# Digit by digit on 128 partitions, or eight at a time on 8: how a decode step picks its 256 best keys

## The chip, the cores and the metric

The kernel runs on one core of a Trainium2 chip. The metric is the time of one execution in microseconds of the device, as a median over several runs, against the kernel as it stood. TensorE does the matrix products and transposes, VectorE (DVE) and ScalarE (ACT) the work on elements, GpSimd (POOL) issues the gathers from the paged caches, SyncE (SP) the loads of weights.

## What is computed

A step of a two-layer decoder trunk for two groups that share weights: a prompt of 256 rows, and eight samples of one new token each, with 1024 cached tokens. Layer 0 runs differential attention (A) and an indexer-sparse attention (B). In B every sample scores its 1025 keys with a small indexer and attends only to the 256 best:

```python
sc = relu(einsum('bqhd,bkd->bqhk', qi, ki) * IDX_DIM ** -0.5)       # four indexer heads
score = einsum('bqh,bqhk->bqk', wi * IDX_HEADS ** -0.5, sc)         # (8, 1, 1025) for the samples
_, sel = lax.top_k(score, 256)
ks, vs = fetch_k(sel), fetch_v(sel)
p = softmax(einsum('bqhd,bqkd->bhqk', q, ks) * HEAD_DIM ** -0.5)
```

The kernel does not gather the 256 keys: it computes B's scores for all 1025 and adds -1e30 to those that are not among the 256. All arithmetic is in float32.

## The kernel before, in words

One list, `ORDER`, is written out by hand in `even_order` and `odd_order`: events such as `("rows", 0, i, t)` (project chunk i of the input projection for prompt tile t) or `("compress", 0, r)` (one step of the 32 of a block compression). Each engine walks through the list and issues its own part of each event, in that order. So all engines follow one order; where one of them is late, those that need its result wait at a semaphore. On VectorE every instruction waits for the one ahead of it.

In layer 0 the list goes through gaps 0 to 15 (input projection, prompt attention), gaps 16 to 31 (two `compress` steps in each, with what is left of the prompt's attention beside them), then eight events `("cache", 1, b)` (TensorE turns the cached rows of sample b by eight transposes, ScalarE copies them out), then sixteen pairs of `compress` steps for the other half. Beside these runs A's decode attention: `score_a` (VectorE multiplies and sums a gathered 128x2048 tile, L2331 and L2334), `peak`, `shift`, `exp_sum`, `sums`, and `a_values` (L1312 and L1320, on tiles that POOL gathers at L811 once their buffer is free).

The top 256 goes so. `index_sum` (three events, gaps 12 to 14) sums the four heads by a matmul onto 8 partitions, one per sample, and VectorE copies 1025 columns into `work`. `top` takes the eight largest (MAX8, L2164) and overwrites them by -3e38 (MATCH_REPLACE8, L2166); 32 such rounds are spread over the list: two in gaps 17 and 19, two in gaps 30 and 31, seven in the `cache` events, 21 in the second compression. `kept` turns what was overwritten into the mask, and `own_mask` and `mask_keys` spread it onto 128 partitions by matmuls that add to B's scores.

Other names: `work` and much else lies in the buffer `KC`; PSUM is split into rings, and `O` and `DB` have one bank each, so whoever fills them waits until the last user has read it. `gelu` is VectorE's part of the compression's activation (L1905 to L1909).

Of the kernel before, what the change touches and what calls it, by code (L numbers as in the profile page):

```python
# [15 lines left out]
I32 = mybir.dt.int32  # L16
ALU = mybir.AluOpType
# [56 lines left out]

def constants():
    c = np.zeros((128, N_CONST), np.float32)

    def put(name, a):
        at, n = CONST[name]
        c[:a.shape[0], at:at + n] = a  # L80
# [37 lines left out]
    put("bm128", grouped.T)  # L118
    return c
# [87 lines left out]
def even_order():  # L207
# [5 lines left out]
    def product():  # L213
# [12 lines left out]
            12: [("index_sum", 0)], 13: [("index_sum", 1)], 14: [("index_sum", 2), ("top_mask",)]}  # L226
# [5 lines left out]
    for gap in range(16):  # L232
# [19 lines left out]
        if gap in tops:  # L252
            order.append(("top_prompt", tops[gap]))
        order += gaps.get(gap, [])

    first = {16: [("combine", 7), ("output", 6), ("prep", 0, 4), ("prep", 0, 5)] + product() + [("gated", 0, LAST[0])],
             17: [("query", "b"), ("probs", 7), ("top", 1)],
             18: [("own", "b"), ("output", 7)] + product(), 19: [("top", 1)],
# [3 lines left out]
             27: [("output", 10), ("probs", 11), ("peak", "a")], 28: [("peaks", "a"), ("output", 11)],  # L262
             29: [("shift", "a")], 30: [("exp_sum", "a"), ("top", 1)], 31: [("sums", "a"), ("top", 1)]}
# [15 lines left out]
    tops = [2] * 5 + [1, 1, 0] + [2] * 4 + [1]  # L279
    for i in range(16):  # L280
# [7 lines left out]
        order += ([("top", tops[i])] if i < len(tops) and tops[i] else []) + ([values.pop(0)] if values else [])  # L288
        order += side.get(i, []) if i not in (2, 4) else []
    assert not keys  # L290
# [7 lines left out]
    assert sum(e[1] for e in order if e[0] == "top") == TOPK_S // 8  # L298
# [89 lines left out]
def build(nc, ins, outs):  # L388
    ctx = ExitStack()
    with ctx:  # L390
# [36 lines left out]
        work = KC[0:8, 512:1537]  # L427
# [11 lines left out]
        kept_keys = SM[:, :, :].rearrange("p a c -> p (a c)")[0:8, 512:1536]  # L439
# [398 lines left out]
        def _(pe):  # L838
# [352 lines left out]
            def index_sum(part):  # L1191
# [3 lines left out]
                n = 512 if part < 2 else 1  # L1195
                mm(DB.filling[0:8, 0:n], small[:, 16:24], IR[:, part * 512:part * 512 + n],
                   start=True, stop=True).then_inc(DB.full, 1)

            def own_mask():
                pe.wait_ge(sem("kept"), 1)  # L1200
                pe.wait_ge(O.free, O.claim())
                mm(O.filling[:, 0:1], C("e128", 8), small[0:8, 50:51], start=True, stop=True).then_inc(O.full, 1)
# [1519 lines left out]
```

## Time and profile before

| | us |
|---|---|
| median of 3 runs | 826.94 (823.4, 826.94, 831.84) |
| the profiled execution | 828.67 |
| its span in the trace | 826.9 |
| TensorE busy | 755.6 |
| VectorE busy | 426.0 |
| ScalarE busy | 241.2 |
| POOL busy | 164.6 |

Engines work beside one another, so busy times don't add up. A row of the timeline gives the start, the length, the engine, the line of the kernel and what was written from what; in brackets how long the engine sat idle ahead of it and who ended that. TensorE's f32 matmul shows as two records.

### The profile page before, as it was taken

The page shows a single profiled execution, that of the slowest core. Times are in us where ns is not written, and L with a number is a line of the kernel's source. Part 1 is how long each engine was busy: PE and PEld are TensorE (multiplying, and loading weights), DVE is VectorE, ACT ScalarE, POOL GpSimd, SP SyncE. Part 2 cuts the span into 40 slices and gives each one's busy share as a digit, 9 for nine tenths or more (in the row PEclk, how much of TensorE's full clock was granted, in tenths as well). Part 3 has the DMA queues.
Part 4 walks back from the last instruction along what each step waited for, and adds up shares of the span by engine and source line. Part 5 has one row for each costly group of instructions (what it writes and reads, how often), then busy time and mean ns, then how long its engine had stood idle before and what let it go on. Part 6 is the DMA issues. An engine that isn't in the chain of part 4 may idle for free.

```text
span 826.9 us, 12677 instructions
## 1 busy us (share of the span) xinstructions
PE 755.6 (91%) x4874; PEld 404.9 (49%) x4874; DVE 426.0 (52%) x958; ACT 241.2 (29%) x601; POOL 164.6 (20%) x202
## 2 busy tenths in 40 slices
PE   6789999999898899999999998899899799999896
PEld 4456555444454334434454554555464455564543
DVE  2203598999968989645253243323654425421214
ACT  5324333222214101122254323333320233242222
POOL 0332412011330233430101022511131001001000
PEclk9999999999999799999999999999998999999899
DMA  8656668889896678796695394777779967856901
GB/s 287 206 203 220 242 244 320 309 307 376 281 321 209 228 245 299 229 340 247 218 321 183 126 405 166 282 265 273 262 248 386 377 252 284 304 173 258 356 1 54
DMA packets 67829, 213.08 MB, mean 258 GB/s; under 512 B 5056, under 2 KB 28785, under 8 KB 61881
## 3 DMA queue, kind: packets, MB, share of 16 engines
q0 software_dynamic: 20320, 142.55, 47.1%
q1 hardware_dynamic: 47288, 69.62, 24.0%
q8 instruction: 39, 0.64, 0.3%
q14 instruction: 22, 0.17, 0.1%
q10 hardware_dynamic: 160, 0.11, 0.0%
HBM read 206.22 MB, written 64.68 MB: 328 GB/s over the span
## 4 chain that ended last, share of the span: by engine, by line
PE 64%; DVE 17%; DMA 7%; ACT 5%; issue 5%; another core or an unknown queue 1%; POOL 0%; DVEq 0%; ACTq 0%; SPq 0%
PE psum L914 28%; PE psum L980 10%; PE psum L844 7%; PE psum L925 4%; DMA ring<-in_w_in_odd 4%; DVE SA L2334 3%; PE psum L1069 2%; DVE ring L2331 2%; PE psum L895 2%; DMA ring<-in_cache_a_v,index_a 2%; PE psum L1035 2%; PE psum L1320 2%; PE psum L1165 1%; ACT Z L1463 1%
## 5 line engine op out<-in xcount | busy, mean ns | idle before, releaser
L914 PE MATMUL psum<-ring,XB 128*128 128x512 f32 (+3 forms) x760 | 329.3, 587 | 4.1 <-DMA ring<-in_w_in_odd 3.3
L914 PEld LDWEIGHTS psum<-ring,XB 128*128 128x128 f32 x760 | 144.4, 195 | 161.3 <-issue 153.8
L980 PE MATMUL psum<-Z,ring 128*128 128x512 f32 x256 | 119.7, 613 | 2.1 <-issue 1.2
L1892 DVE TENSOR_TENSOR RT<-Z,const 128x128 f32<-128x128 f32 (+6 forms) x43 | 11.5, 267 | 145.1 <-ACT Z L1553 112.5
L980 PEld LDWEIGHTS psum<-Z,ring 128*128 128x128 f32 x256 | 47.2, 193 | 61.9 <-issue 60.8
L1553 ACT ACTIVATE Z<-psum,stat 128x512 f32<-128x512 f32 (+3 forms) x38 | 24.1, 635 | 179.6 <-PE psum L914 172.4
L925 PE MATMUL psum<-ring,XB 128*8 128x128 f32 (+3 forms) x1664 | 49.9, 267 | 4.7 <-issue 3.1
L925 PEld LDWEIGHTS psum<-ring,XB 128*8 128x8 f32 x1664 | 41.6, 89 | 23.0 <-issue 22.0
L1717 ACT ACTIVATE SM<-SM,stat 128x128 f32<-128x128 f32 (+4 forms) x56 | 26.9, 480 | 72.5 <-DVE stat L2081 71.4
L1463 ACT COPY NW<-psum 128x512 f32<-128x512 f32 (+1 forms) x56 | 32.7, 584 | 47.9 <-PE psum L844 41.6
L2164 DVE MAX8 small<-KC 8x8 f32<-8x1025 f32 x32 | 38.9, 1217 | 1.6
L2166 DVE MATCH_REPLACE8 KC<-small,KC 8x1025 f32<-8x1025 f32 x32 | 38.4, 1200 | 0.0
L844 PE MATMUL psum<-const,Z 128*128 128x128 f32 (+4 forms) x220 | 31.2, 276 | 7.4 <-DVEq L2453 3.9
L1575 ACT COPY Z<-psum 8x128 f32<-8x128 f32 (+3 forms) x104 | 26.2, 252 | 36.4 <-PE psum L925 24.0
L844 PE MATMUL psum<-const,ring 128*128 128x128 f32 (+1 forms) x192 | 29.4, 296 | 7.9 <-ACT Z L1463 4.0
L895 PE MATMUL psum<-ring,XB 128*128 128x512 f32 (+1 forms) x72 | 32.2, 597 | 2.6 <-DMA ring<-in_w_in_even 1.6
L844 PEld LDWEIGHTS psum<-const,Z 128*128 128x128 f32 (+4 forms) x220 | 23.9, 144 | 20.6 <-issue 10.6
L1069 PE MATMUL psum<-Z,PT 128*128 128x128 f32 x168 | 26.5, 297 | 6.1 <-issue 2.5
L844 PEld LDWEIGHTS psum<-const,ring 128*128 128x128 f32 (+1 forms) x192 | 21.9, 144 | 18.9 <-issue 13.7
L1463 ACT COPY PT<-psum 128x256 f32<-128x256 f32 (+4 forms) x34 | 15.2, 447 | 53.0 <-PE psum L844 51.9
L1069 PEld LDWEIGHTS psum<-Z,PT 128*128 128x128 f32 x168 | 22.7, 202 | 15.9 <-issue 12.5
L811 POOL DMA_INDIRECT ring<-in_cache_a_k,index_a x11 | 10.7, 974 | 82.3 <-DVE SA L2334 73.8
(347 smaller groups left out, 902.0 us busy)
## 6 DMA issues: line engine op xcount, KB each, us to landing
ring<-in_w_in_odd SPq DMA_DIRECT2D x9, 2048.0 KB, 13.2
ring<-in_w_in_even SPq DMA_DIRECT2D x6, 2048.0 KB
ring<-in_cmp_w SPq DMA_DIRECT2D x4, 2048.0 KB
ring<-in_w_in_odd SPq DMA_DIRECT2D x8, 1024.0 KB
out_s_d_k<-in_state_d_k POOLq DMA_DIRECT2D x8, 1022.0 KB
out_s_d_v<-in_state_d_v POOLq DMA_DIRECT2D x8, 1022.0 KB
Z<-in_cmp_w POOLq DMA_DIRECT2D x5, 1024.0 KB, 8.0
ring<-in_state_d_v POOLq DMA_DIRECT2D x5, 1024.0 KB, 7.6
```

The lines of the kernel that those rows point to most:

```text
L844: return nc.tensor.transpose(out, in_, C("ident", n)[:, 0:n])
L895: mm(P.filling[:, 0:n], xT[:, k, t * 128:(t + 1) * 128], w[:, k * n:(k + 1) * n], start=k == 0, stop=False)
L914: last = mm(out[:, 0:n], xT[:, k, t * 128:(t + 1) * 128], w[:, k * n:(k + 1) * n], start=k == 0, stop=k == KT - 1)
L925: last = mm(out[32 * g:32 * g + 8, 0:q], xTs[:, k, :], w[:, k * n + g * q:k * n + (g + 1) * q], start=k == 0, stop=k == KT - 1)
L980: last = mm(out[:, h * 512:(h + 1) * 512], w[:, (r % 16) * CH + h * 128:(r % 16) * CH + h * 128 + 128], rowsT[:, at:at + 512], start=r == ...
L1069: last = mm(out[:, m * HD:(m + 1) * HD], PT[0:u["kw"], i * 128:(i + 1) * 128], u["v"][m][k], start=k == 0, stop=k == u["kt"] - 1)
L1463: copy(dst, src).then_inc(T.free, 1)
L1575: copy(z[0:8, g * q:(g + 1) * q], P.reading[32 * g:32 * g + 8, 0:q]).then_inc(s, 1)
L1717: act(x, x, ACT.Exp, scale=-1.0, bias=stat[:, (n % 2) * 4 + m:(n % 2) * 4 + m + 1], accum_out=stat[:, 64 + (n % 4) * 4 + m:65 + (n % 4) * ...
L2164: V.max(w8, x).then_inc(step, 1)
L2166: V.match_replace(x, w8, x, -BIG).then_inc(step, 1)
L2334: V.tensor_reduce(SA[:, at:at + 32], ap(slot[:, 0:1], [64, 32], [1, 64]), AX.X, add).then_inc(sem("scored"), 1)
```

## The change

The scores now come out of `index_sum` on 128 partitions: partition p holds 64 of the 1024 keys (segment p // 8) of sample p % 8, with the new token's key as a 65th column that counts in the last segment alone. `index_sum` is one event: twenty matmuls with 32 columns of weights each, then twelve VectorE instructions that split each float into a high and a low 16-bit half and make both order-preserving. Then the 256th largest value is found as a threshold, digit by digit: for the high half six digits (up to 7 candidates each), for the low half six, and four more on the rank of the key, which settles ties. For each digit VectorE makes the candidates, compares the 65 values with each of them, and sums (three instructions, up to 455 elements); a matmul with the 0/1 matrix `same8` sums the counts over the 16 segments of a sample; VectorE turns the totals into the next threshold (two instructions). There are 17 `select` events, one in each of gaps 28 to 31, one in each of the eight `cache` events, and one in each of the first five pairs of the second compression. `kept` writes the mask for 128 partitions, and `own_mask` and `mask_keys` use an enlarged 0/1 matrix. 346 more columns of constants are loaded at the start.

```diff
+DIGITS = tuple((phase, n, width) for phase, digits in
+               enumerate((((7, 8192), (7, 1024), (7, 128), (7, 16), (7, 2), (1, 1)),) * 2
+                         + (((4, 256), (7, 32), (7, 4), (3, 1)),)) for n, width in digits)
...
-             27: [("output", 10), ("probs", 11), ("peak", "a")], 28: [("peaks", "a"), ("output", 11)],
-             29: [("shift", "a")], 30: [("exp_sum", "a"), ("top", 1)], 31: [("sums", "a"), ("top", 1)]}
+             27: [("output", 10), ("probs", 11), ("peak", "a")], 28: [("peaks", "a"), ("output", 11)] + select(),
+             29: [("shift", "a")] + select(), 30: [("exp_sum", "a")] + select(), 31: [("sums", "a")] + select()}
...
         order += [("cache", 1, b)] + ([("hid_out", 0, b // 2 - 1)] if b in (2, 4) else [])
-        order += ([("new_probs", "a")] if b == 2 else [("gelu", 0, 0)] if b == 5 else []) + ([("top", 1)] if b else [])
+        order += ([("new_probs", "a")] if b == 2 else [("gelu", 0, 0)] if b == 5 else []) + select()
         order += [values.pop(0)] if b in (6, 7) else []
...
# TensorE
+            def select(i):
+
+                if i:
+                    n = DIGITS[i - 1][1]
+                    pe.wait_ge(sem("counted"), i)
+                    pe.wait_ge(O.free, O.claim())
+                    mm(O.filling[:, 0:n], CK("same8"), counts[:, 0:n], start=True, stop=True).then_inc(O.full, 1)
...
# VectorE
-            def top(n):
-                take_largest(work, n, small[0:8, 52:60])
+            def select(i):
+
+                t = level_of[:, i % 2 * 8:i % 2 * 8 + 1]
+                if i:
+                    _, n, width = DIGITS[i - 1]
+                    last = level_of[:, (i - 1) % 2 * 8:(i - 1) % 2 * 8 + 8]
+                    eng.wait_ge(O.full, O.arrive())
+                    ts(last[:, 1:1 + n], O.reading[:, 0:n], float(TOPK_S), float(width), ALU.is_ge, mul)\
+                        .then_inc(O.free, 1)
+                    wait_own(O.free)
+                    V.tensor_reduce(t, last[:, 0:1 + n], AX.X, add).then_inc(step, 1)
+                    wait_own(step)
+                if i == len(DIGITS):
+                    return
+                phase, n, width = DIGITS[i]
+                if i and phase > DIGITS[i - 1][0]:
+                    scale, below = ((65536.0, low), (4096.0, CK("rank")))[phase - 1]
+                    ts(high, high, t, scale, sub, mul).then_inc(step, 1)
+                    wait_own(step)
+                    tt(high, high, below, add).then_inc(step, 1)
+                    wait_own(step)
+                    V.memset(t, 0.0).then_inc(step, 1)
+                    wait_own(step)
+                ts(cand[:, 0:n], CK("digit")[:, 0:n], float(width), t, mul, add).then_inc(step, 1)
+                wait_own(step)
+                tt(ap(above[:, 0:1], [65, n], [1, 65]), ap(high[:, 0:1], [0, n], [1, 65]),
+                   ap(cand[:, 0:1], [1, n], [0, 65]), ALU.is_ge).then_inc(step, 1)
+                wait_own(step)
+                V.tensor_reduce(counts[:, 0:n], ap(above[:, 0:1], [65, n], [1, 65]), AX.X, add)\
+                    .then_inc(sem("counted"), 1)
+                wait_own(sem("counted"))
```

The order of instructions changes at three places that matter below. Rows are one engine's instructions in its order, with the line of the kernel they stand in; a name and a shape are what is written, then the sources.

VectorE in gap 12, ahead: the prompt's own top rounds (L2164, L2166), the copy of 512 score columns, then the softmax of the prompt's attention (L2092, L2094).

```order
L2164 MAX stat<-BM 128x8
L2166 MATCH_REPLACE BM<-stat,BM 128x128
L2235 COPY KC<-psum 8x512
L2092 RECIPROCAL stat<-stat 128x2
L2094 TENSOR_SCALAR stat<-stat,lam 128x1
```

The same place now; of the twelve instructions the first seven are shown.

```order
L2222 MATCH_REPLACE BM<-stat,BM 128x128
L2325 TENSOR_SCALAR KC<-psum 128x65
L2328 CAST KC<-KC 128x65
L2330 CAST KC<-KC 128x65
L2332 TENSOR_SCALAR KC<-KC 128x65
L2335 TENSOR_SCALAR KC<-KC 128x65
L2337 TENSOR_TENSOR KC<-KC 128x65
L2339 TENSOR_TENSOR KC<-KC 128x65
```

What stands behind them, the softmax of the prompt's attention, has moved back by eleven instructions, while the copies of gaps 13 and 14 are gone.

VectorE at the end of gap 31, before: `sums` of A with its writing of the probabilities into `PD`, then the round of gap 31.

```order
L2402 TENSOR_TENSOR SA<-SA,dec 128x520
L2405 TENSOR_TENSOR SA<-SA 128x260
L2410 TENSOR_TENSOR PD<-SA,const 128x2048
L2164 MAX small<-KC 8x8
L2166 MATCH_REPLACE KC<-small,KC 8x1025
```

The same place now, with one `select` whole: the first row reads the matmul's totals from PSUM.

```order
L2518 TENSOR_TENSOR PD<-SA,const 128x2048
L2246 TENSOR_SCALAR KC<-psum 128x7
L2249 TENSOR_REDUCE KC<-KC 128x1
L2262 TENSOR_SCALAR KC<-KC 128x7
L2264 TENSOR_TENSOR KC<-KC 128x455
L2267 TENSOR_REDUCE KC<-KC 128x7
```

Two instructions that need no other engine have become five, of which the first needs a matmul.

TensorE from `sums` (L1299) through the first `cache` events, before: L844 is the transpose, L1305 is `new_probs`.

```order
L1299 MATMUL psum<-dec,const 128x8
L980 MATMUL psum<-Z,ring 128x512 x4
L844 MATMUL psum<-const,XB 128x128 x16
L844 MATMUL psum<-const,ring 128x128 x8
L1305 MATMUL psum<-SA,const 8x4
```

TensorE now, from the second `cache` event to the third: L887 is the transpose, L1361 `new_probs`, L1253 the matmul of a `select`.

```order
L887 MATMUL psum<-const,XB 128x128 x8
L1253 MATMUL psum<-KC 128x7
L887 MATMUL psum<-const,ring 128x128 x8
L1361 MATMUL psum<-SA,const 8x4
L1253 MATMUL psum<-KC 128x1
```

The transposes of one sample after another followed each other directly; now a matmul that waits for VectorE's counts stands behind each eight of them.

## Rows read from the trace of the kernel before

**Rows 1.** Stretches: PE, PEld, DVE, ACT, POOL busy, granted clock, DMA share, GB/s.

```profile
188.00:210.00 22.00, 20.02 (x75) 9.49 (x75) 21.27 (x22) 3.43 (x11) 4.61 (x6) 1.00 1.00 384
...
262.00:266.00 4.00, 2.63 (x21) 1.82 (x19) 3.75 (x7) 3.56 (x8) 0.94 (x1) 1.00 1.13 368
...
270.00:274.00 4.00, 4.00 (x12) 0.58 (x12) 3.88 (x5) 0.59 (x1) 0.00 (x0) 0.50 0.51 209
...
300.00:320.00 20.00, 20.00 (x81) 7.45 (x80) 18.88 (x33) 1.60 (x4) 8.67 (x9) 1.00 0.64 215
```

**Rows 2.** Groups of the page: the rounds; busy us, mean ns of one.

```profile
L2164 DVE MAX8 small<-KC 8x8 f32<-8x1025 f32 x32 | 38.9, 1217 | 1.6
L2166 DVE MATCH_REPLACE8 KC<-small,KC 8x1025 f32<-8x1025 f32 x32 | 38.4, 1200 | 0.0
```

**Rows 3.** Timeline of VectorE, gaps 12 to 20.

```profile
161.39 0.68 DVE L2235 COPY KC<-psum 8x512 f32<-8x512 f32 x1
...
199.85 1.22 DVE L2164 MAX8 small<-KC 8x8 f32<-8x1025 f32 x1
...
210.15 0.29 DVE L2081 CUSTOM_DVE_ANT_0 SM<-psum,BM 128x128 f32<-128x128 f32 x1
```

**Rows 4.** Timeline of TensorE, gaps 14 to 24: where it waited.

```profile
173.66 0.44 PE L844 MATMUL psum<-const,SM 128*128 128x128 f32 x2 [0.67 <-DVE SM L2098]
...
211.96 0.44 PE L844 MATMUL psum<-const,SM 128*128 128x128 f32 x2 [2.40 <-ACT SM L1717]
...
226.09 3.67 PE L980 MATMUL psum<-Z,ring 128*128 128x512 f32 x8 [0.88 <-ACT Z L1653]
```

**Rows 5.** Groups of VectorE, shapes kept apart: small operations on 128 partitions.

```profile
L1896 DVE TENSOR_TENSOR Z<-Z,RT 128x64 f32<-128x64 f32 x20 | 4.5, 225 | 0.7
...
L2362 DVE TENSOR_REDUCE dec<-SA 128x4 f32<-128x92 f32 x1 | 0.3, 311 | 0.0
...
L2254 DVE TENSOR_REDUCE stat<-KC 128x1 f32<-128x513 f32 x1 | 0.7, 686 | 0.0
...
L2261 DVE TENSOR_SCALAR PN<-const,KC 128x8 f32<-128x8 f32 x2 | 0.5, 232 | 0.1
...
L2116 DVE TENSOR_TENSOR stat<-stat,Z 128x4 f32<-128x4 f32 x2 | 0.3, 164 | 0.1
```

**Rows 6.** Timeline of VectorE, `sums` of A to `gelu`.

```profile
254.80 0.21 DVE L2395 RECIPROCAL dec<-psum 128x8 f32<-128x8 f32 x1 [2.02 <-PE psum L1299]
...
255.25 0.70 DVE L2402 TENSOR_TENSOR SA<-SA,dec 128x520 f32<-128x520 f32 x1
...
256.56 2.29 DVE L2410 TENSOR_TENSOR PD<-SA,const 128x2048 f32<-128x2048 f32 x1
...
272.02 1.23 DVE L1905 TENSOR_TENSOR XB<-XB 128x1024 f32<-128x1024 f32 x1
273.28 0.69 DVE L1907 TENSOR_SCALAR XB<-XB 128x1024 f32<-128x1024 f32 x1
```

**Rows 7.** Timeline of TensorE, `sums` of A to the second compression.

```profile
254.41 0.28 PE L1299 MATMUL psum<-dec,const 128*128 128x8 f32 x2
...
270.10 1.91 PE L1312 MATMUL psum<-Z,PNT 8*32 8x512 f32 x2
...
284.57 1.06 PE L1320 MATMUL psum<-ring,PD 128*32 128x512 f32 x8 [2.63 <-DMA ring<-in_cache_a_v,index_a]
285.57 5.40 PE L980 MATMUL psum<-Z,ring 128*128 128x512 f32 x8
...
291.89 3.70 PE L980 MATMUL psum<-Z,ring 128*128 128x512 f32 x8
```

**Rows 8.** Timeline of POOL: the gather that waits for TensorE's use of its buffer.

```profile
274.18 1.87 POOL L811 DMA_INDIRECT ring<-in_cache_a_v,index_a  x1 [5.80 <-PE psum L1320]
```

**Rows 9.** VectorE, then TensorE: an idle TensorE takes a result of VectorE.

```profile
376.32 0.15 DVE L2240 TENSOR_TENSOR small<-small,psum 128x1 f32<-128x1 f32 x1
...
376.63 1.09 PE L1207 MATMUL psum<-SM,const 8*128 8x512 f32 x2 [1.10 <-DVE small L2240]
```

More of the change, by code:

```diff
@@ L118, in constants @@
     put("bm128", grouped.T)
+    put("rank", L - 64 * (p[:, None] // 8) - np.arange(65)[None])
+    put("e128r", grouped[p % 8])
+    put("segment", p[:, None] // 8 == np.arange(SEGS)[None])
+    put("same8", p[:, None] % 8 == p[None] % 8)
+    put("digit", np.broadcast_to(np.arange(1, 8), (128, 7)))
+    put("own_cap", np.where(p[:, None] // 8 == SEGS - 1, BIG, -131072.0))
+    put("own_row", p[:, None] // 8 == SEGS - 1)
     return c
@@ L287, in even_order @@
         order += side[i] if i in (2, 4) else []
-        order += ([("top", tops[i])] if i < len(tops) and tops[i] else []) + ([values.pop(0)] if values else [])
+        order += select() + ([values.pop(0)] if values else [])
         order += side.get(i, []) if i not in (2, 4) else []
-    assert not keys
+    assert not keys and not selects
     order += [("gelu", 1, 0), ("out_rows", 0, 0, 0), ("turn", "b"), ("open_out", 0, 0, 1, 4), ("turn_new", "b"), ("taken", 0, 0),
@@ L426, in build, with CK @@
         posr = KC[0:64, 0:128]
-        work = KC[0:8, 512:1537]
+        found, at = {}, 512
+        for name, n in (("high", 65), ("low", 65), ("above", 7 * 65), ("spread_w", 56), ("level", 16), ("cand", 8),
+                        ("counts", 8), ("consts", N_SELECT)):
+            found[name] = KC[:, at:at + n]
+            at += n
+        above, spread_w, level_of, cand, counts = (found[k] for k in ("above", "spread_w", "level", "cand", "counts"))
+        high, low = found["high"], found["low"]
+        def CK(name):
+            first, n = SELECT[name]
+            return found["consts"][:, first - N_CONST:first - N_CONST + n]
         peak_rows = KC[0:8, 0:128]
@@ L2191, in kept @@
+                wait_own(step)
+                tt(small[:, 50:51], low[:, 64:65], CK("own_row"), mul).then_inc(sem("kept"), 1)
                 wait_own(sem("kept"))
@@ L2207, in head_weights @@
                 wait_own(O.free)
[L2208 removed]
+                ts(spread_w[:, 24:32], C("bm128"), small[:, 10:11], None, mul).then_inc(step, 1)
                 wait_own(step)
@@ L2230, in keys, with index_sum @@
                     wait_own(DB.free)
-            def index_sum(part):
-                n = 512 if part < 2 else 1
+            def index_sum():
                 eng.wait_ge(DB.full, DB.arrive())
-                V.tensor_copy(work[:, part * 512:part * 512 + n], DB.reading[0:8, 0:n]).then_inc(DB.free, 1)
+                eng.wait_ge(sem("select_in"), 16)
+                raw, change, negative = above[:, 0:65], above[:, 65:130], above[:, 130:195]
+                ts(raw, DB.reading[:, 0:65], 0.0, None, add).then_inc(DB.free, 1)
                 wait_own(DB.free)
+                bits = raw.bitcast(U16)
+                V.tensor_copy(low, ap(bits[:, 0:1], [2, 65])).then_inc(step, 1)
+                wait_own(step)
+                V.tensor_copy(high, ap(bits[:, 1:2], [2, 65])).then_inc(step, 1)
+                wait_own(step)
+                ts(negative, high, 32768.0, None, ALU.is_ge).then_inc(step, 1)
+                wait_own(step)
+                for half, top in ((high, 32767.0), (low, 65535.0)):
+                    ts(change, half, -2.0, top, mul, add).then_inc(step, 1)
+                    wait_own(step)
+                    tt(change, change, negative, mul).then_inc(step, 1)
+                    wait_own(step)
+                    tt(half, half, change, add).then_inc(step, 1)
+                    wait_own(step)
+                ts(high[:, 64:65], high[:, 64:65], CK("own_cap"), None, ALU.min).then_inc(step, 1)
+                wait_own(step)
+                V.memset(level_of[:, 0:1], -32768.0).then_inc(step, 1)
+                wait_own(step)
             def own_mask():
```

60 lines of the change are left out of this document (40 added, 20 removed).

## The prediction

> **What bounds the kernel now.** I read the busy times first, then the chain of waits, then stretches, then the timelines of three engines around each place that the edit touches. TensorE is busy for 755.6 of 826.9 us, VectorE for 426.0: the removed rounds are expensive on an engine that is not the bound on average. What an edit on VectorE is worth depends on the stretch, and there are three kinds here.
>
> Up to about 226 us VectorE sets the pace: from 188 to 210 us it is busy 21.27 of 22 us while TensorE has holes [rows 1], and TensorE's waits end on VectorE's results or on ScalarE's that follow them: 0.67, 2.40 and 0.88 us [rows 4]. In the second compression TensorE is full (20.00 of 20) although VectorE is busy 18.88 with rounds [rows 1]; nothing waits for VectorE there, and what ends TensorE's waits is a gather, 2.63 us at 284.57 [rows 7]. In between, in the `cache` events, TensorE turns a sample, ScalarE copies it, and VectorE works through rounds that nobody waits for: TensorE is busy 2.63 of 4 us [rows 1].
>
> **The change, part by part.** The 32 rounds cost 38.9 + 38.4 = 77.3 us [rows 2]. Only two of them, those of gaps 17 and 19, lie in the first stretch. The first starts at 199.85 [rows 3]; at 1.22 + 1.20 us and a little between instructions two rounds take 5.1 us off VectorE ahead of the softmax at 210.15 [rows 3]. The other 30 are hidden behind TensorE, so taking them away gives nothing by itself.
>
> Against these stands the new `index_sum`, in the same stretch. Twelve small instructions, most on 128x65: 0.225 us each by the 128x64 operation [rows 5] and 0.03 between them, 3.0 us in all, for three copies of which the first took 0.68 [rows 3]; the second has its size, the third one element (0.15 by [rows 9]): 1.6 us with gaps. So VectorE is 1.4 us late from gap 14 on and, once the rounds are gone, 5.1 - 1.4 = 3.7 us early. TensorE follows the first of these: it already waits there (the 0.67) [rows 4], so it comes 1.4 us late to gap 16. Then its wait of 2.40 vanishes, of which 1.0 is left as a gain, and of the 0.88 about half (ScalarE's copy still has to follow a matmul). Gain 1.5 us. From both sides: 3.3 (2.40 + 0.88, if `index_sum` costs nothing in the end), and a loss of 1.4, if TensorE doesn't win back what the conversion costs. I take 1.5, worked out from the waits. On TensorE `index_sum` streams as many columns as before (16 x 64 and four against 1025), where it waits for VectorE anyway: nothing; without that cover a fraction of a us.
>
> Now the digits. One digit with seven candidates is on VectorE: read the totals from PSUM, 0.23 (128x8, [rows 5]); sum eight values, 0.16 by the small operation, up to 0.31 by the reduction of 92 [rows 5]; make candidates, 0.23; compare 455 elements, 0.63, since 128x520 takes 0.70 [rows 6] and 128x64 0.225, about 1.04 ns an element; sum 455, 0.63, from 0.686 for 513 [rows 5]; five gaps of 0.03, as between 273.25 and 273.28 [rows 6]. That is 2.03 us. A digit of one candidate takes 1.22, one that also opens a new phase 2.74. All 16 come to about 30 us instead of 77.
>
> But each digit also crosses to TensorE and back. VectorE's result at 376.47 starts an idle TensorE at 376.63, 0.16 [rows 9]; two records of a matmul with eight columns take 0.28 from 254.41 [rows 7]; VectorE reads that sum at 254.80, 0.11 later [rows 6]. So 0.55 us a hop, and a digit takes 2.6 us if TensorE is at once there. The matmul stands in TensorE's order, and behind it are queued the transposes of the next sample, `a_values` and the compression. Whether this holds TensorE up depends on what TensorE has between two digits.
>
> In gaps 28 to 31 and in the second compression that is four matmuls, eight records, 3.70 us at 291.89 [rows 7]: more than 2.6. No stall; VectorE's `exp_sum` comes a good us later, still ahead of the matmul that needs it. There each digit costs its matmul alone: nine of them at 0.12 (what the pair takes of a pipelined TensorE) make 1.1 us; at the full 0.28, 2.5.
>
> In the `cache` events the step is shorter. From the `sums` matmul at 254.41, by way of the four matmuls of gap 31 (3.7), to `a_values` at 270.10 [rows 7], seven of them fit into some 12 us, 1.7 each: less than 2.6. Here the digits decide. VectorE ends `sums` at 256.56 + 2.29 = 258.85 [rows 6], before that it can't begin digit 3. Up to the matmul of `select` 10, the last ahead of `a_values`, lie in a row: digits 3, 4, 7, 8 and 9 (5 x 2.03), digit 5 (1.22), digit 6 with the new phase (2.74), `new_probs` (0.2), `gelu` in front of digit 9 (1.23 + 0.69 + 1.23 and gaps, 3.25, [rows 6]), six hops at 0.55 (five digits, and one more since `new_probs` uses the same bank `O`), and 0.16 into the last matmul. The sum is 21.0 us; the matmul starts at 279.9 instead of `a_values` at 270.10: **9.8 us late**. From both sides: at 0.15 for each small instruction and 0.25 a hop, 18.1, so 6.9 late; at 0.31 for each small reduction and 0.8 a hop, 23.6, so 12.4 late.
>
> This is passed on in full. The gather that TensorE next waits for was issued at 274.18 [rows 8], after `a_values` had freed its buffer; with `a_values` 9.8 us later POOL issues it 9.8 us later too, and all gathers and state copies behind it in POOL's queue. The 2.63 us wait is no cushion, then; if the gathers land faster it is one, of at most 2.6.
>
> The rest: `kept` writes 128x1024 in place of 8x1024, while VectorE waits for TensorE; `own_mask` and `mask_keys` have the same columns; the load of 177 KB of constants precedes its use by over 100 us. All nothing; the load at most half a us of the first transfers' bandwidth.
>
> Sum: -1.5 + 9.8 + 1.1 = +9.4 us. The profiled execution took 828.67, which gives 838; it lies 1.7 above the median of 826.94. Against the median: **836 us**, 1.1% slower.
>
> **The rivals.** *The digits stay hidden* (not slower). If a digit and its hop fit into the step of a `cache` event, 1.7 us, TensorE finds each count ready, and the change costs its nine matmuls and wins 1.5: 826.5. Against it: two instructions of 455 elements alone take 1.26 [rows 5, 6], and `gelu` stands among them.
>
> *The freed time of VectorE comes back.* 77 - 30 us lie free; if a stretch bound by VectorE shortens by what it is relieved of, without my loss, that is 2.40 + 0.88 = 3.3 us: 823.6. More would need waits on VectorE which the rows of the compression don't show [rows 1]. The Trainium skill has a rule for it (Trainium Kernel Development and Optimization, Best Practices: always tile to 128 partitions). It speaks for this edit, and the busy time should obey it; taken as a statement on the end, with 47 us off the path, it would give 780. The trace does not bear this out, as TensorE is full beside the rounds.
>
> *A slower clock after the stalls.* TensorE ran at 0.50 of full speed, 1.2 instead of 2.4 GHz, from 270 to 274 us, after it had been busy 2.63 of 4 us between 262 and 266 [rows 1]; two steps of the compression took 5.40 instead of 3.70 at 285.57 [rows 7]. Longer stalls can keep it low while it works again: two more pairs at that price, doubled where all of a pair is slow, cost 3.4 to 7; with the hops slower as well, 841. The Trainium skill names the same (TensorE: Matmul & The Clock Gate, Part 1): a monitor passes half the pulses of the clock when the array has been too little busy. This trace agrees, with its 0.50.
>
> **How the numbers follow.** My forecast has a chance of 0.55, the hidden digits 0.13, the returned time 0.07, the clock 0.25. The forecast's own bounds: 6.9 - 3.3 + 0.6 = +4 less some of the cushion of 2.6, so 828; and 12.4 + 1.4 + 2.5 = +16, so 843. This takes in the clock, and leaves out the two fast cases, up to 0.2. One per cent, 8.3 us, is about what a measurement of this kernel can tell from no change: the bound is 835.2, and my sum lies just above. Slower by over 1%: 0.6 of the forecast's 0.55 and nine tenths of the clock's 0.25, 0.55. Faster by over 1%: 0.04 of the returned time's 0.07, if there is a wait on VectorE that I have not seen. Within 1%: the other 0.41.
>
> **What would show it.** In the changed kernel TensorE should wait for VectorE's counts five or six times among the `cache` events, one to two us each, and begin `a_values` some eight us later than at 270. The compare and the sum of 455 should read about 630 ns each. VectorE's busy time should fall by some 40 us, and in the second compression it should idle without TensorE becoming faster. The wait of 2.40 at `probs` should be gone. I am wrong if TensorE shows no waits on the counts, if `a_values` begins no later than before, or if a later transfer takes up the delay.

## The result, and the profile after

The changed kernel takes 838.12 us in the median (836.48 to 842.18, four runs), the kernel before 826.4 us beside it on the same chip (823.4 to 831.84, four runs). The record lists a fifth execution of the changed kernel, at 834.95 us, which the median leaves out. The ratio is 1.0132, with a 95% interval from 1.0073 to 1.0192: 1.3% slower, 6 to 16 us. Ratios here and below compare undisturbed (fast) executions alone, so they are not quotients of the medians beside them. The profiled execution of the changed kernel took 842.18 us, its span is 840.4. In the lines of the code everything has moved down: a transpose is L887 now (L844 before), a step of the compression L1023 (L980), `a_values` L1368 and L1376 (L1312 and L1320), the output projection L957 (L914), and the matmul of a `select` is L1253.

VectorE is relieved: 375.9 us busy against 426.0. TensorE's list of waits has a new first entry. The columns are the line that waited, who ended it, the sum, how often, and the longest:

```profile
PE psum L1253 <- DVE KC L2267: 7.3, 6, 3.0
PE psum L957 <- DMA ring<-in_w_in_odd: 6.5, 1, 6.5
...
PE psum L1376 <- DMA ring<-in_cache_a_v,index_a: 3.7, 2, 2.1
```

The first line is TensorE waiting for VectorE's counts. The stretches of [rows 1], now:

```profile
188.00:210.00 22.00, 19.93 (x81) 9.84 (x82) 19.84 (x26) 6.24 (x22) 5.58 (x8) 1.00 1.04 397
262.00:266.00 4.00, 2.91 (x14) 2.51 (x15) 1.77 (x7) 1.69 (x5) 0.00 (x0) 0.50 0.83 295
270.00:274.00 4.00, 3.68 (x17) 2.88 (x15) 3.03 (x8) 2.82 (x6) 0.00 (x0) 0.50 0.67 250
300.00:320.00 20.00, 20.00 (x74) 7.91 (x73) 9.88 (x39) 1.69 (x3) 7.57 (x8) 1.00 0.76 252
```

In the second compression (last row) VectorE has fallen from 18.88 to 9.88 of 20 us, and TensorE is full as before. In the `cache` events (second and third) TensorE now runs at a granted clock of 0.50, where at 262 to 266 us it had 1.00.

The timeline of TensorE around the three places of [rows 4], which are 175.82 (gap 14), 211.56 (`probs` in gap 21) and 224.89 (behind `own_a` in gap 24) now:

```profile
165.58 0.33 PE L887 MATMUL psum<-const,SM 128*128 128x128 f32 x1 [1.76 <-DVE SM L2154]
...
167.55 8.16 PE L957 MATMUL psum<-ring,XB 128*128 128x512 f32 x16
...
175.82 0.44 PE L887 MATMUL psum<-const,SM 128*128 128x128 f32 x2
176.19 0.49 PE L1078 MATMUL psum<-QK 64*128 64x128 f32 x4
176.61 7.13 PE L957 MATMUL psum<-ring,XB 128*128 128x512 f32 x16
...
211.56 0.38 PE L887 MATMUL psum<-const,SM 128*128 128x128 f32 x2
...
224.89 3.67 PE L1023 MATMUL psum<-Z,ring 128*128 128x512 f32 x8
```

The waits of 0.67, 2.40 and 0.88 are gone; in their place stands 1.76 us at gap 12, behind the twelve instructions of the conversion, and the sixteen matmuls of the input projection that follow take 8.16 us where the next sixteen take 7.13: the granted clock was 0.71 from 165 to 168 us and 0.79 from 168 to 172, and 1.00 in both stretches before. TensorE is 2.2 us late at gap 14 (175.82 against 173.66), and 1.2 us ahead at gap 24 (224.89 against 226.09).

TensorE in the `cache` events, `a_values`, the gather behind it, and the output projection of layer 0, which answer to [rows 7]:

```profile
260.14 0.39 PE L1253 MATMUL psum<-KC 128*128 128x7 f32 x2 [1.57 <-DVE KC L2267]
...
262.66 0.59 PE L1253 MATMUL psum<-KC 128*128 128x7 f32 x2 [1.20 <-DVE KC L2267]
...
265.62 0.56 PE L1253 MATMUL psum<-KC 128*128 128x1 f32 x2 [0.43 <-DVE PNT L2526]
...
268.89 0.60 PE L1253 MATMUL psum<-KC 128*128 128x7 f32 x2 [0.91 <-DVE KC L2267]
...
274.32 0.59 PE L1253 MATMUL psum<-KC 128*128 128x7 f32 x2 [0.32 <-DVE KC L2267]
...
279.68 0.59 PE L1253 MATMUL psum<-KC 128*128 128x7 f32 x2 [2.96 <-DVE KC L2267]
280.20 1.91 PE L1368 MATMUL psum<-Z,PNT 8*32 8x512 f32 x2
...
293.39 1.06 PE L1376 MATMUL psum<-ring,PD 128*32 128x512 f32 x8 [1.67 <-DMA ring<-in_cache_a_v,index_a]
...
391.67 1.10 PE L957 MATMUL psum<-ring,XB 128*128 128x512 f32 x2 [1.18 <-issue]
```

`a_values` starts at 280.20 instead of 270.10. All of that is VectorE's chain, as its timeline shows: one digit, the next one's first instruction, `gelu`, and the first instruction of the digit behind it.

```profile
260.64 0.17 DVE L2246 TENSOR_SCALAR KC<-psum 128x7 f32<-128x7 f32 x1 [0.55 <-PE psum L1253]
260.84 0.16 DVE L2249 TENSOR_REDUCE KC<-KC 128x1 f32<-128x8 f32 x1
261.04 0.23 DVE L2262 TENSOR_SCALAR KC<-KC 128x7 f32<-128x7 f32 x1
261.31 0.64 DVE L2264 TENSOR_TENSOR KC<-KC 128x455 f32<-128x455 f32 x1
261.98 0.63 DVE L2267 TENSOR_REDUCE KC<-KC 128x7 f32<-128x455 f32 x1
263.36 0.17 DVE L2246 TENSOR_SCALAR KC<-psum 128x7 f32<-128x7 f32 x1 [0.76 <-PE psum L1253]
...
274.30 1.23 DVE L1961 TENSOR_TENSOR XB<-XB 128x1024 f32<-128x1024 f32 x1
...
277.67 0.17 DVE L2246 TENSOR_SCALAR KC<-psum 128x7 f32<-128x7 f32 x1
```

A digit takes 1.97 us. The hop, from the end of VectorE's sum over TensorE's matmul to the start of VectorE's read of it, takes 0.55 at the full clock and 0.76 at half of it. VectorE has no other wait from 258.13, its first instruction of digit 3, but for `new_probs`: it works or it waits for a count, and TensorE waits for it in turn.

POOL's gather of [rows 8] now starts at 284.28, 10.1 us later than at 274.18:

```profile
284.28 0.94 POOL L854 DMA_INDIRECT ring<-in_cache_a_v,index_a  x1 [9.07 <-PE psum L1376]
```

### The profile page after: what moved, and what is told of

Read it like the earlier page. It is cut to its first block, busy times and chain, and to the rows that moved or that the text cites. A ratio compares the mean times of both kernels' runs of the same rounds, so it can differ in the third digit from the quotient of the medians.

```text
span 840.4 us, 12834 instructions
## 1 busy us (share of the span) xinstructions
PE 765.9 (91%) x4940; PEld 418.4 (50%) x4940; DVE 375.9 (45%) x959; ACT 240.9 (29%) x601; POOL 163.8 (19%) x202
## 4 chain that ended last, share of the span: by engine, by line
PE 69%; DVE 14%; DMA 7%; issue 5%; ACT 4%; another core or an unknown queue 1%; DVEq 0%; ACTq 0%; SPq 0%
PE psum L957 28%; PE psum L1023 12%; PE psum L887 8%; PE psum L968 4%; DMA ring<-in_w_in_odd 4%; PE psum L1112 3%; PE psum L938 3%; PE psum L1078 2%; DMA ring<-in_cache_a_v,index_a 2%; PE psum L1376 2%; DVE SA L2442 2%; DVE ring L2439 1%; PE psum L1208 1%; PE psum L1297 1%
## 5 line engine op out<-in xcount | busy, mean ns | idle before, releaser
L957 PE MATMUL psum<-ring,XB 128*128 128x512 f32 (+3 forms) x760 | 331.4, 590 | 7.6 <-DMA ring<-in_w_in_odd 6.5
L957 PEld LDWEIGHTS psum<-ring,XB 128*128 128x128 f32 x760 | 144.9, 196 | 165.5 <-issue 154.9
L1023 PE MATMUL psum<-Z,ring 128*128 128x512 f32 x256 | 116.8, 600 | 1.4 <-issue 1.2
L1948 DVE TENSOR_TENSOR RT<-Z,const 128x128 f32<-128x128 f32 (+6 forms) x43 | 11.5, 267 | 148.7 <-ACT Z L1609 124.7
L1023 PEld LDWEIGHTS psum<-Z,ring 128*128 128x128 f32 x256 | 46.5, 190 | 59.0 <-issue 58.0
L887 PE MATMUL psum<-const,Z 128*128 128x128 f32 (+4 forms) x220 | 31.1, 275 | 7.3 <-DVEq L2561 3.9
L887 PE MATMUL psum<-const,ring 128*128 128x128 f32 (+1 forms) x192 | 31.5, 311 | 3.6 <-ACT Z L1519 1.4
L887 PEld LDWEIGHTS psum<-const,Z 128*128 128x128 f32 (+4 forms) x220 | 23.9, 144 | 20.5 <-issue 11.6
L887 PEld LDWEIGHTS psum<-const,ring 128*128 128x128 f32 (+1 forms) x192 | 24.4, 156 | 14.3 <-issue 10.9
L1519 ACT COPY Z<-psum 128x512 f32<-128x512 f32 x33 | 19.3, 585 | 29.8 <-PE psum L887 28.4
L2439 DVE TENSOR_TENSOR ring<-ring,Z 128x2048 f32<-128x2048 f32 x11 | 25.2, 2292 | 0.5
```

Source lines behind the costliest of these rows:

```text
L887: return nc.tensor.transpose(out, in_, C("ident", n)[:, 0:n])
L957: last = mm(out[:, 0:n], xT[:, k, t * 128:(t + 1) * 128], w[:, k * n:(k + 1) * n], start=k == 0, stop=k == KT - 1)
L1023: last = mm(out[:, h * 512:(h + 1) * 512], w[:, (r % 16) * CH + h * 128:(r % 16) * CH + h * 128 + 128], rowsT[:, at:at + 512], start=r == ...
L1519: copy(dst, src).then_inc(T.free, 1)
L2439: tt(kv, kv, ap(queries[:, 0:1], [0, 4], [1, 512]), mul).then_inc(step, 1)
```

## The experiments

My theory: TensorE stands in VectorE's chain of digits among the `cache` events, and that alone makes the kernel slower. The rivals: the slower clock behind the stalls, and, for the other sign, VectorE's freed time. The table has the starts on TensorE of the compression step behind gap 24, of `a_values` and of the output projection of layer 0, all counted from the transpose that starts at 131.07 us in before, ahead of anything changed. A start in a trace is exact to a fraction of a microsecond, though it is that of one execution; the intervals of the ratios reach 0.3 to 0.65%, 2 to 5 us, to either side.

| kernel | gap 24 | `a_values` | projection | median us | ratio (95%) |
|---|---|---|---|---|---|
| before | 95.0 | 139.0 | 252.0 | 826.4 | |
| after | 93.9 | 149.2 | 260.7 | 838.12 | 1.0132 (1.0073 to 1.0192) |
| e1, no digit in the `cache` events | 93.7 | 137.9 | 246.6 | 823.76 | 0.9984 (0.9947 to 1.0021) |
| e2, no hop | 93.3 | 136.9 | 245.9 | 824.01 | 0.9979 (0.9951 to 1.0007) |
| e3, two rounds moved | 91.7 | 135.2 | 249.8 | 825.05 | 1.0001 (0.997 to 1.0033) |
| e4, `gelu` behind the digits | 93.5 | 146.1 | 258.2 | 834.66 | 1.0128 (1.0081 to 1.0176) |
| e5, e1 with a late conversion | 91.3 | 137.4 | 247.4 | 822.31 | 0.9937 (0.9907 to 0.9967) |
| e6, TensorE kept warm | 94.0 | 148.4 | 258.7 | 837.14 | 1.0129 (1.0064 to 1.0193) |
| e7, e1 with three matmuls | 93.4 | 138.9 | 254.9 | 827.8 | 0.9996 (0.9963 to 1.0029) |
| e8, e1 with a busy VectorE | 94.2 | 139.0 | 262.1 | 835.97 | 1.0116 (1.0072 to 1.016) |
| e9, before without 21 rounds | 96.0 | 139.5 | 249.2 | 826.97 | 1.0006 (0.997 to 1.0042) |
| e10, e5 with the conversion in a hole | 91.4 | 135.6 | 243.0 | 820.21 | 0.9934 (0.9899 to 0.997) |

Ratios are against runs of before on the same chip at the same time: 825.85 us in the median for e1 to e4, 827.39 for e5 to e8, 825.9 for e9 and e10.

**e1: no digit in the `cache` events.** The selects not taken there move into the pairs of the second compression.

```diff
-        order += ([("new_probs", "a")] if b == 2 else [("gelu", 0, 0)] if b == 5 else []) + select()
+        order += [("new_probs", "a")] if b == 2 else [("gelu", 0, 0)] if b == 5 else []
```

> The changed kernel, but no select in the eight cache events: digits 0 to 3 in gaps 28 to 31 as they are, the other 13 one in each of the first 13 pairs of the second compression. Theory (a digit with its hop is longer than a cache event, and TensorE waits for the counts): no wait on the counts, a_values begins at 269 to 270 us instead of 280.2, and the whole is within 3 us of the kernel before: 1.2 won in the first stretch, 16 matmuls at 0.12 to 0.28 lost. Rival (the change costs what its added instructions cost, wherever they stand): as slow as the changed kernel, 9 to 12 us over the kernel before.

The loss is gone: 823.76 us, and no wait of TensorE on a count. `a_values` comes 11.3 us earlier than in the changed kernel, with every digit, hop and matmul still there.

**e2: the digits where the change put them, without the crossing.** VectorE reads its own counts, and TensorE has no matmul for them; the sum over the 16 segments of a sample is left out.

```diff
-                    mm(O.filling[:, 0:n], CK("same8"), counts[:, 0:n], start=True, stop=True).then_inc(O.full, 1)
...
-                    ts(last[:, 1:1 + n], O.reading[:, 0:n], float(TOPK_S), float(width), ALU.is_ge, mul)\
...
+                    ts(last[:, 1:1 + n], counts[:, 0:n], float(TOPK_S), float(width), ALU.is_ge, mul)\
...
```

> The changed kernel with the hop left out: no matmul sums the counts over the 16 segments, VectorE makes the next threshold from its own partition's counts (so the mask is not the reference's); all VectorE instructions stay where they are. Theory (it is the crossing to TensorE that turns VectorE's work into a wait): 0 to 3 us faster than the kernel before, TensorE without waits in the cache events, although VectorE has the same work there. Rival (VectorE's work alone is too long in the cache events, and what follows it comes late): 5 us or more slower than the kernel before.

824.01 us: VectorE's own work for the digits, among the same `cache` events, costs nothing. It is TensorE's place in the chain that costs, not VectorE's work in it.

**e4: `gelu` behind the digits.** In the changed kernel, `("gelu", 0, 0)` stands behind the last `cache` event instead of the sixth.

```diff
-    order += [("gelu", 0, 1)]
+    order += [("gelu", 0, 0), ("gelu", 0, 1)]
```

> The changed kernel with gelu(0, 0), three VectorE instructions of 3.2 us, taken out from between digits 8 and 9 and put behind the last cache event. Theory (VectorE's work from the end of sums to digit 9 and the hops follow one another without slack): a_values begins 3.0 to 3.5 us earlier than in the changed kernel, at about 277, and the time falls by as much, 834 to 835.5. Rival (TensorE's low clock or ScalarE's copies set the pace in the cache events): no change.

The last digit's wait and `a_values` on TensorE:

```profile
275.81 0.59 PE L1253 MATMUL psum<-KC 128*128 128x7 f32 x2 [0.32 <-DVE KC L2267]
276.34 1.91 PE L1368 MATMUL psum<-Z,PNT 8*32 8x512 f32 x2
```

The wait of 2.96 has become 0.32, and `a_values` comes 3.1 us earlier than in the changed kernel (146.1 against 149.2), the length of `gelu`. The projection comes 2.5 us earlier. The time cannot confirm it: the medians stand 8.8 us above before's here and 11.7 in the changed kernel, but the ratios, 1.0128 and 1.0132, hardly differ, and both differences are within the intervals.

**e6: TensorE kept warm.** Three matmuls whose results are overwritten fill TensorE's waits.

```diff
+                    pe.wait_ge(O.free, O.claim())
+                    if 4 <= i <= 11:
+                        for _ in range(3):
+                            mm(O.filling[:, 0:128], CK("same8"), CK("same8"), start=True, stop=True)
                     pe.wait_ge(sem("counted"), i)
-                    pe.wait_ge(O.free, O.claim())
```

> The changed kernel; in the cache events TensorE does three matmuls of 128 columns into the bank O ahead of each wait for counts (select 4 to 11), whose results are overwritten. It is there to keep TensorE busy while it waits, so the granted clock should stay above the 0.60 of the stretch from 260 to 290 us. Theory: VectorE's chain sets the pace, so a_values comes at most 1 us earlier (hops of 0.55 in place of 0.76), and the transposes and a_values themselves save up to 2 us more: 835 to 838. Rival, the slower clock is what makes the stall: a_values 4 us or more earlier, 832 or less. If the extra matmuls stand in the way of the counts, TensorE's waits move onto them and a_values comes later.

The stretch of the `cache` events in the changed kernel, and then in this one:

```profile
260.00:290.00 30.00, 23.72 (x99) 15.60 (x100) 18.76 (x50) 11.16 (x20) 4.91 (x5) 0.60 0.51 177
```

```profile
260.00:290.00 30.00, 23.68 (x142) 16.34 (x143) 18.79 (x49) 11.17 (x20) 4.76 (x5) 0.89 0.55 188
...
276.67 0.94 PE L1254 MATMUL psum<-KC 128*128 128x128 f32 x6 [2.25 <-DVE KC L2249]
278.46 0.57 PE L1256 MATMUL psum<-KC 128*128 128x7 f32 x2 [0.86 <-DVE KC L2270]
278.96 1.91 PE L1371 MATMUL psum<-Z,PNT 8*32 8x512 f32 x2
```

The clock rose from 0.60 to 0.89, and `a_values` came 0.9 us earlier, not 4: the slower clock is not what makes the stall. It prices the clock's part of the chain, though, at about 1 us, the longer hops: at a clock of 1.00 those of the same seven-candidate digits took 0.55. The matmuls could not cover `gelu` (the 2.25), since they need the bank `O` that the digit behind `gelu` frees; the granted clock was 0.56 from 278 to 282, and `a_values` itself still ran at half speed (1.91). So e6 does not test one thing: `a_values` and the two groups of matmuls behind it, 5.8 us in the changed kernel and here, took 3.2 in e1 at the full clock. The profile of before paid these 2.6 as well. The time, 837.14, agrees with the theory's 835 to 838, although the granted clock over whole executions is back where before has it: 0.969 to 0.977 in e6, 0.964 to 0.987 in before beside it, 0.956 to 0.966 in the changed kernel.

**e3: the gain alone.** Before, with the two rounds of gaps 17 and 19 put into the second compression, and without digits or conversion.

```diff
-             17: [("query", "b"), ("probs", 7), ("top", 1)],
-             18: [("own", "b"), ("output", 7)] + product(), 19: [("top", 1)],
+             17: [("query", "b"), ("probs", 7)],
+             18: [("own", "b"), ("output", 7)] + product(),
...
-    tops = [2] * 5 + [1, 1, 0] + [2] * 4 + [1]
+    tops = [2] * 5 + [1, 1, 1] + [2] * 4 + [2]
```

> The kernel before, with only the two rounds of gaps 17 and 19 moved into the second compression (pairs 7 and 12). Theory (only these two of the 32 rounds lie on the path): TensorE's waits of 2.40 and 0.88 us at 212 and 226 go, 2 to 3.3 us faster than the kernel before. Rival (no round lies on the path): no change; rival (all rounds cost in proportion): the moved rounds cost the same where they are now, no change either, but with a wait for them in the second compression.

At gap 24 it is 3.4 us ahead, about the upper bound that the prediction gave for this term (3.3), and `a_values` is 3.8 us ahead. But the time is that of before. TensorE in the second compression has waits that before doesn't show or has shorter:

```profile
325.59 1.75 PE L999 MATMUL psum<-W,XB 128*63 128x128 f32 x7 [2.13 <-DVE Z L2489]
...
357.92 1.33 PE L844 MATMUL psum<-const,Z 128*128 128x128 f32 x8 [2.10 <-DVEq L2453]
```

Two more rounds in a stretch where VectorE was busy 18.88 of 20 us [rows 1] are no longer hidden: about 2.1 + 1.0 us come back (the second wait was 1.06 in before), and the first group of compression matmuls behind each wait takes 4.75 and 5.10 us instead of 3.70, 2.5 more, at a granted clock that fell to 0.50 from 325 to 330 us and to 0.79 from 360 to 365. My expectation missed this. So VectorE's slack there was small, which raised the question whether its freed time is worth something after all.

**e9: the freed time alone.** Before, with the 21 rounds of the second compression left out, so that the mask differs.

```diff
-        order += ([("top", tops[i])] if i < len(tops) and tops[i] else []) + ([values.pop(0)] if values else [])
+        order += [values.pop(0)] if values else []
```

> The kernel before without the 21 rounds of the second compression: what is left of the 256 best is then found by 11 rounds alone, so the mask differs. This takes 51 us from VectorE where TensorE is full, and touches nothing else. Theory: nothing waits for VectorE there, and the time is that of before: a ratio of 0.997 to 1.002, and the output projection of layer 0 begins 252 us (250 to 252) behind the transpose at 131.07, as in before. Rival: the freed time comes back in that stretch, as the version without digits in the cache events, which began the projection 246.6 behind it, seemed to show: 4 us less, a ratio of 0.995 or below.

826.97 us, a ratio of 1.0006: VectorE is busy 373.6 us instead of 426.0, and 52 us less of it give nothing in the time. The trace begins the projection 2.8 us earlier than that of before, but for another reason, which stands in the stretch of the `cache` events, `a_values`, and the first full pair:

```profile
260.00:290.00 30.00, 23.68 (x127) 11.01 (x126) 27.12 (x40) 13.83 (x24) 8.61 (x8) 1.00 0.80 288
...
271.34 1.04 PE L1311 MATMUL psum<-Z,PNT 8*32 8x512 f32 x2
...
284.04 3.70 PE L979 MATMUL psum<-Z,ring 128*128 128x512 f32 x8
```

From `a_values` to the first full pair it took 12.7 us, before 15.5 (270.10 to 285.57, [rows 7]), although up to `a_values` both kernels do the same: in this execution TensorE kept the clock of 1.00, in that of before it had 0.50 from 270 us [rows 1]. That pair itself then took 3.70 us where before's took 5.40 [rows 7]. The profiled execution of before so carries 2.8 + 1.7 = 4.5 us of half clock here that need not occur. The lead that e1 wins between `a_values` and the projection, 4.3 us, which I took for freed time, is no larger than this.

**e8: VectorE busy again.** e1 with 42 MAX8 on 8x585 in the second compression, none of which is used.

```diff
-        order += select() + ([values.pop(0)] if values else [])
+        order += select() + ([("load", loads[i])] if loads[i] else []) + ([values.pop(0)] if values else [])
...
+                    V.max(small[0:8, 52:60], KC[0:8, 512:1097]).then_inc(step, 1)
```

> The version without digits in the cache events, with 40 MAX8 on 8x585 in the second compression, where before had its 20 rounds; their results are not used. That gives VectorE back about what the change took from it there. Theory: nothing waits for VectorE in that stretch, so the time is that of the version without them, 823.8 (ratio 0.997 to 1.000), and the waits of TensorE are the same. Rival, VectorE's freed time came back there (that version began the output projection 5.4 us earlier than before): the projection begins 3 to 5 us later again, 826 to 828.

835.97 us: neither theory had that. The load, a group of the page, is 31.8 us:

```profile
L2230 DVE MAX8 small<-KC 8x8 f32<-8x585 f32 x42 | 31.8, 758 | 1.5
```

And the selects of the first pairs, on TensorE:

```profile
300.13 0.39 PE L1254 MATMUL psum<-KC 128*128 128x7 f32 x2 [2.83 <-DVE KC L2273]
...
305.41 0.39 PE L1254 MATMUL psum<-KC 128*128 128x7 f32 x2 [0.26 <-DVE KC L2273]
...
314.35 0.60 PE L1254 MATMUL psum<-KC 128*128 128x7 f32 x2 [3.92 <-DVE KC L2273]
```

It doesn't answer the question about before, as e9 does; it shows the loss a second time, in another place. In a pair of 4.75 us, four MAX8 (3.0), a digit (2.0) and the hop (0.55) don't fit, and TensorE waits for the counts: 7.0 us in three waits. Against e1 the time is 12 us longer in the median, 11 by the ratios.

**e7: the price of the matmul.** e1, where each `select` does its matmul three times.

```diff
+                    for _ in range(2):
+                        mm(O.filling[:, 0:n], CK("same8"), counts[:, 0:n], start=True, stop=True)
```

> The version without digits in the cache events, where every select does its matmul three times into the same place: 32 extra matmuls, all where TensorE is full. Theory: one costs 0.12 us there (a pair of the compression took 4.75 with a select and 4.63 without), so 32 cost 3.8 us, a pair grows by 0.24 to some 5.0, and the time by the same: 827.6, a ratio of 1.002. Rival: each costs the 0.28 of an idle pair of records, 9 us, 832.7, a ratio of 1.009.

The time, 827.8, is the theory's 827.6, but not for the theory's reason. Before beside it was slower too, so the ratio is 0.9996 where 1.002 was expected, and the trace gives another price. The pairs:

```profile
287.13 0.51 PE L1254 MATMUL psum<-KC 128*128 128x7 f32 x4
287.49 0.37 PE L1255 MATMUL psum<-KC 128*128 128x7 f32 x2
287.79 1.07 PE L1378 MATMUL psum<-QK,PD 128*32 128x512 f32 x8
...
292.98 1.06 PE L1378 MATMUL psum<-ring,PD 128*32 128x512 f32 x8
```

A pair takes 5.19 us (292.98 - 287.79) against 4.75 in e1, so the two extra matmuls cost 0.22 each, nearer to the 0.28 of an idle pair of records than to 0.12. What one `select` costs among other work is shown by the changed kernel itself, at the last one:

```profile
308.68 3.70 PE L1023 MATMUL psum<-Z,ring 128*128 128x512 f32 x8
312.22 0.28 PE L1253 MATMUL psum<-KC 128*128 128x3 f32 x2
...
313.43 3.70 PE L1023 MATMUL psum<-Z,ring 128*128 128x512 f32 x8
...
318.05 2.41 PE L1023 MATMUL psum<-Z,ring 128*128 128x512 f32 x5
```

With the `select` (128x3) a pair takes 4.75 us (313.43 - 308.68), without it 4.62 (318.05 - 313.43): 0.13. Why the first costs less than the ones repeated behind it was not tried further.

**e5 and e10: what the early stretch is worth.** In e5, on top of e1, VectorE at gap 12 only copies the totals out of PSUM, and the other eleven instructions of the conversion are an event `bits` in gap 28, ahead of the first digit; in e10 this event stands at the end of gap 24.

```diff
-             27: [("output", 10), ("probs", 11), ("peak", "a")], 28: [("peaks", "a"), ("output", 11)] + select(),
+             27: [("output", 10), ("probs", 11), ("peak", "a")], 28: [("peaks", "a"), ("output", 11), ("bits",)] + select(),
...
+                ts(above[:, 0:65], DB.reading[:, 0:65], 0.0, None, add).then_inc(DB.free, 1)
+                wait_own(DB.free)
+
+            def bits():
+
                 raw, change, negative = above[:, 0:65], above[:, 65:130], above[:, 130:195]
-                ts(raw, DB.reading[:, 0:65], 0.0, None, add).then_inc(DB.free, 1)
-                wait_own(DB.free)
...
```

> The version without digits in the cache events, with one more edit: at gap 12 VectorE only copies the 65 totals out of PSUM, and the eleven instructions that make them order-preserving stand at gap 28, ahead of the first digit. Theory: the conversion is what spends the gain of the two removed rounds in the stretch that VectorE sets. TensorE should be 3.3 us earlier than before behind gap 24 and at a_values (1.1 with the conversion at gap 12), and the time 2 us below that of the version without digits in the cache events: 821.5 to 822.5 beside a median of 825.85, a ratio of 0.995 to 0.996. Rival: the early lead runs into the gather that TensorE waits for behind a_values, and the time stays at 823.8, a ratio of 0.998. If the eleven instructions (2.6 us) delay exp_sum in gap 30, TensorE waits at sums and the lead is gone before a_values.

Gap 24 comes 2.4 us earlier than in e1, 3.7 earlier than in before. At `a_values` only 0.5 of it is left: the conversion makes the first digit late, and TensorE waits for it in gap 29.

```profile
245.88 0.39 PE L1253 MATMUL psum<-KC 128*128 128x7 f32 x2 [1.82 <-DVE KC L2267]
```

The time is 822.31, a ratio of 0.9937 as against the 0.995 to 0.996 expected.

> The version with the late conversion, its eleven instructions moved from gap 28 to the end of gap 24, where VectorE sat idle for 2.25 us in that version's trace. Theory: the wait of 1.82 us for the counts of the first digit goes, and a_values comes 1.5 us earlier than in that version, 135 to 136 us behind the transpose at 131 us (before: 139.0); the time falls by 1 us or so, to a ratio of 0.991 to 0.993. Rival: the eleven instructions hold up the reciprocal at 227.3 that the prompt's attention needs, TensorE waits there in place of gap 28, and the time stays at 0.994.

The wait is gone, and `a_values` stands at 135.6, 3.4 us ahead of before; the projection is 9.0 us ahead, of which 4.5 is before's half clock. The time is 820.21 us, 0.9934: below before by more than the interval, and not told apart from e5. A digit-by-digit selection that stays out of TensorE's short steps is thus faster than both kernels, by 0.7% against before.

## Where the prediction was right, and which of its steps missed

836 us was forecast, 838.12 measured, slower than before as forecast. The mechanism is the one named: e1 and e2 each remove TensorE's part in the chain, and each brings the time back to that of before or a little below. That the number came within 2.2 us is in part luck: the steps below that missed go both ways.

- **The early gain, -1.5.** Measured 1.1 at gap 24. The two rounds alone are worth 3.4 (e3), so the conversion costs 2.3, where 1.8 was allowed. The step that missed is where it lands: the whole conversion stands at gap 12, so TensorE waits 1.76 us there and loses 1.0 more on the matmuls behind it, at the lower clock, and winning back the 0.67 of gap 14 [rows 4] leaves it 2.2 late, where 1.4 was worked out.
- **The chain, +9.8.** From VectorE's 258.13 to the last matmul at 279.68 it is 21.55 us; 21.0 were summed. A digit took 1.97 for 2.03, the hop 0.55 at the full clock as worked out, but 0.76 at half of it in most places. VectorE began only 0.75 earlier than before, not 1.5, and the last matmul itself, which the sum left out, held `a_values` back by 0.5 at half the clock. So `a_values` comes 10.1 us later, where the two terms together gave 8.3. The waits are six, of 0.3 to 3.0 us, and the list puts a seventh (0.43) down to `new_probs`; "one to two us each" was too regular: the longest is `gelu`'s, as e4 shows.
- **Passed on in full.** Nearly: POOL's gather is 10.1 late, TensorE's step behind it 8.8 (293.39 against 284.57), since the wait there is 1.67 instead of 2.63, and one of 0.47 for the gather ahead of it is gone. That the wait is no cushion missed by these 1.4 us; the first of the gathers took POOL 0.94 instead of 1.87. At the projection 8.6 are left (391.67 against 383.07). That is against a trace of before with 4.5 us of half clock behind `a_values`; against e9's, which had the full clock there, the projection is 11.5 late (260.7 against 249.2).
- **The nine matmuls, +1.1.** 0.13 each where a pair shows it, as taken.
- **The rest of the time.** 11.7 us separate the medians, the forecast's sum was 9.4; the difference is within the interval. The profiled execution of before, on which the sum rests, carried the 4.5 us that e9 shows can be absent. From the projection to the end the twelve traces differ by up to 10 us (439 for e1, 449 for after), and this follows no edit. TensorE does the same there in all of them, 3013 records: they kept it busy 403.0 us in e1, at a granted clock of 0.99, and 412.0 in after, at 0.96. So the two differ there by the clock. After and before differ there by 4.9 us, 2.1 of busy time and for the rest mainly a wait for layer 1's weights, 6.5 us against 3.3. Whether the change has a part in that is not shown.
- **VectorE's busy time.** It fell by 50.1 us, not by some 40. The compare and the sum read 634 and 627 ns for the 630 forecast (groups of the page: busy us, mean ns of one). But the 30 us for 16 digits counted the gaps between instructions, in which VectorE is not busy, and "some 40" is less than the prediction's own 77.3 - 30 - 1.4.

```profile
L2264 DVE TENSOR_TENSOR KC<-KC 128x455 f32<-128x455 f32 x12 | 7.6, 634 | 0.4
L2267 DVE TENSOR_REDUCE KC<-KC 128x7 f32<-128x455 f32 x12 | 7.5, 627 | 0.4
```

The first rival, hidden digits, is right of e1's place, where a pair lasts 4.75 us, and wrong of the `cache` events. The returned time is refuted by e9 for the 21 rounds of the second compression; the two early rounds do give 3.4 us at gap 24 (e3). Here stands the rule of the Trainium skill (Trainium Kernel Development and Optimization, Best Practices), to tile to 128 partitions always: VectorE's busy time obeyed it, and the time of the kernel did not, by 1.3% the other way. The clock was real, 0.60 granted in the stretch, but raising it to 0.89 gives back about 1 us at `a_values` and 2 at the projection (e6): a smaller part of the loss, with the 2.6 us of `a_values` and the matmuls behind it not tested. The Trainium skill's account of the clock (TensorE: Matmul & The Clock Gate, Part 1) is that half of its pulses are passed behind too little work; the trace agrees, with 0.50 in TensorE's stalls at 262 to 266 us. That e9 kept 1.00 where before fell to 0.50 on the same instructions is a difference between executions that no run here explains.

## What to carry to other kernels

When work moves from one engine to a loop over two, price the loop, not the work: each step costs the engines' instructions in a row and the hop, and what stands behind it in the other engine's order waits whenever that engine has less to do between two steps. Place such a loop where the other engine's steps are long (here 4.75 us against a digit of 1.97 and a hop of 0.55), and take unrelated long instructions out of the chain. Work moved off an engine is worth something only in the stretches where that engine ends the waits, and a conversion added there can take back two thirds of it.

## What the runs showed of the hardware beyond this

- The hop from VectorE to TensorE and back depends on TensorE's clock: 0.55 us at 1.00, 0.76 at 0.50, and 0.55 for the same digits where e6 kept the clock at 1.00.
- A small matmul of 128x7 or 128x1 that repeats the one ahead of it cost 0.22 us in a full TensorE (e7); one of 128x3 between others, in the changed kernel, cost 0.13.
- The same instructions ran from `a_values` to the first full pair in 15.5 us in one execution and in 12.7 in another (before and e9). Three groups of matmuls make 2.6 of the difference: 1.91, 1.94 and 1.97 us at a granted clock of 0.50, and 1.04, 1.07 and 1.09 at 1.00.
